# A block's matmuls reordered: the high weights of all four slabs, then the low weights of all four

**Profile.** How to read it: one execution, slowest core, us unless ns; L and a number is a source line. 1 busy time by engine, 2 the same in 40 slices (tenths; PEclk the granted TensorE clock), 3 DMA queues, 4 the chain that set the end, 5 groups by cost and what they waited for, 6 DMA issues and landing times.

```text
span 2345.3 us, 38634 instructions
## 1 busy us (share of the span) xinstructions
PE 2322.6 (99%) x14328; PEld 2043.4 (87%) x14328; DVE 1574.5 (67%) x1879; ACT 1177.4 (50%) x1563; POOL 133.5 (6%) x102
## 2 busy tenths in 40 slices
PE   9999999999999999999999999999999999999997
PEld 8888898888898888888888888888888888888886
DVE  7678768776768555788665666677655655655666
ACT  5445744466654444557555445544544544544542
POOL 0004012000012000000000000012000000000002
PEclk9999999999999999999999999999999999999999
DMA  7555555544446554455666555655665555655663
GB/s 249 172 171 171 168 168 183 174 162 162 153 158 200 196 188 158 160 186 178 195 188 188 188 188 179 197 188 175 193 197 187 189 190 182 192 191 181 189 194 119
DMA packets 117092, 424.88 MB, mean 181 GB/s; under 512 B 13343, under 2 KB 13623, under 8 KB 116968
## 3 DMA queue, kind: packets, MB, share of 16 engines
q1 hardware_dynamic: 114192, 415.29, 54.4%
q0 software_dynamic: 2112, 7.43, 1.0%
q10 hardware_dynamic: 664, 0.40, 0.1%
HBM read 420.88 MB, written 2.18 MB: 180 GB/s over the span
## 4 chain that ended last, share of the span: by engine, by line
PE 96%; DVE 2%; ACT 1%; issue 1%; DMA 0%; SPq 0%; DVEq 0%; ACTq 0%
PE GP L450 58%; PE GP L455 30%; PE GP L406 1%; PE PT L505 1%; PE GP L408 1%; PE GP L407 1%; PE OP L419 1%; PE LOG L526 1%; DVE WL L1107 1%; ACT WH L767 0%; DMA X<-x_dram 0%; PE LOG L580 0%; PE PT L419 0%; DVE S L1621 0%; DVE G L1173 0%
## 5 line engine op out<-in xcount | busy, mean ns | idle before, releaser
L1107 DVE TENSOR_TENSOR WL<-RAW,WH 128x1024 fp32r<-128x1024 f32 x784 | 976.0, 1255 | 645.8 <-ACT WH L767 642.4
L767 ACT ACTIVATE WH<-RAW 128x1024 fp32r<-128x1024 f32 x784 | 822.5, 1058 | 921.4 <-PE GP L455 864.6
L450 PE MATMUL GP<-H,WH 128*128 128x512 f32 x4064 | 1031.7, 396 | 0.2 <-DVE S L1137 0.2
L450 PEld LDWEIGHTS GP<-H,WH 128*128 128x128 f32 x4064 | 732.0, 189 | 141.8 <-issue 7.3
L455 PEld LDWEIGHTS GP<-H,WL 128*128 128x128 f32 x4064 | 554.6, 190 | 40.2
L455 PE MATMUL GP<-H,WL 128*128 128x256 f32 x4064 | 566.4, 282 | 0.0
L450 PE MATMUL GP<-G,WH 128*128 128x512 f32 x1792 | 448.8, 392 | 0.6 <-ACT WH L767 0.6
L450 PEld LDWEIGHTS GP<-G,WH 128*128 128x128 f32 x1792 | 322.3, 189 | 58.4 <-ACT WH L767 0.8
L455 PEld LDWEIGHTS GP<-G,WL 128*128 128x128 f32 x1792 | 244.5, 190 | 17.5
L455 PE MATMUL GP<-G,WL 128*128 128x256 f32 x1792 | 249.9, 282 | 0.0
L1129 DVE TENSOR_TENSOR S<-GP,LO 128x512 f32<-128x512 f32 (+1 forms) x145 | 99.3, 685 | 13.3 <-ACT LO L783 12.6
(11 more groups left out here) (231 smaller groups left out, 1221.4 us busy)
## 6 DMA issues: line engine op xcount, KB each, us to landing
RAW<-w_dram SPq DMA_DIRECT2D x784, 512.0 KB, 3.5
B<-bias_rows POOLq DMA_DIRECT2D x14, 512.0 KB, 4.7
X<-x_dram SPq DMA_DIRECT2D x4, 512.0 KB, 8.2
y_dram<-S SPq DMA_DIRECT2D x3, 512.0 KB, 2.8
y_dram<-S SPq DMA_DIRECT2D x2, 256.0 KB, 3.1
ONEHOT<-onehot_dram ACTq DMA_DIRECT2D x1, 148.5 KB
small<-small_dram ACTq DMA_DIRECT2D x1, 122.0 KB, 9.4
ident<-const_dram ACTq DMA_DIRECT2D x1, 64.0 KB
```

Of the source, the lines that this page charges most:

```text
L450: pe.matmul(ps[:, n], wh[:, k, n * P:(n + 1) * P], R2[:, k0 + 4 * j + k], start=(j == 0 and k == 0), stop=False, skip_group_check=True)
L767: act.activation(WH[:, slot], RAW[:, slot], ACT.Copy).then_inc(hi_ready, 1)
L1107: dve.tensor_tensor(WL[:, slot], RAW[:, slot], WH[:, slot].bitcast(F32), ALU.subtract)\
```

**Timings so far.**

- time, median of 3 runs: 2346.01 us (2344.64 to 2346.08)
- profiled execution, own time: 2347.12 us
- its span: 2345.3 us
- TensorE matmul, busy: 2322.6 us (99%)
- VectorE, busy: 1574.5 us (67%)
- ScalarE, busy: 1177.4 us (50%)
- DMA queue of the weights, share of 16 engines: 54.4%
- the chain that ended last: TensorE 96%, VectorE 2%, ScalarE 1%

**Task.**

```python
def even_layer(x, ...):
    h = rms_norm(x, norm_g) @ w_in
    ...
    return x + jnp.concatenate([py, dy], axis=-1) @ w_out

def odd_layer(x, ...):
    h = rms_norm(x, norm_g) @ w_in
    ...
    o = swa_sink_attention(q, k, v, sinks, rel_bias)
    return x + (jax.nn.silu(gate) * o) @ w_out

def second_block(x, ...):
        proj = h @ w_in[l]
        ...
        x = x + (g_a * y_a + g_b * y_b + g_c * y_c) @ w_out[l]
        h = rms_norm_2(x, norm_mlp_g[l])
        x = x + jnp.square(jax.nn.relu(h @ w_mlp_up[l])) @ w_mlp_down[l]
    return rms_norm_2(x, final_g)
```

**Patch.** In `gemm`, where neither the activations nor the tiles of the block are waited for slab by slab, TensorE runs the high matmuls of all slabs of the block and then the low matmuls of all of them. A new semaphore, `highs_used`, tells ScalarE that the high part of a slot is free; VectorE now waits for `subs_used` before it overwrites a low part. The four ticks of a block stand behind two slabs of high weights, behind four, behind two slabs of low weights, and behind four; ScalarE and VectorE place their ticks among the splits of the next block anew.

```diff
             def gemm(R2, nkt=NT, k0=0, ready=None, tiles=None, tick=None):
                 ps = halves_of(open_block())
-                for j in range(nkt // 4):
...
-                    slot = take_high()
...
-                    for k in range(4):
...
-                        for n in range(2):
-                            pe.matmul(ps[:, n], wh[:, k, n * P:(n + 1) * P], R2[:, k0 + 4 * j + k],
-                                      start=(j == 0 and k == 0), stop=False, skip_group_check=True)
-                    take_sub()
-                    for k in range(4):
-                        for n in range(2):
-                            mm = pe.matmul(ps[:, n, 1, :], wl[:, k, n * P:(n + 1) * P], R2[:, k0 + 4 * j + k, 0, :],
-                                           start=False, stop=(4 * j + k == nkt - 1), skip_group_check=True)
-                    mm.then_inc(subs_used, 1)
-                    sub.add()
-                    if tick:
-                        tick(j)
+                for group in [(j,) for j in range(nkt // 4)] if ready or tiles is not None else [range(nkt // 4)]:
+                    for i, j in enumerate(group):
...
+                        pe.wait_ge(hi_ready, sub.value + i + 1)
+                        wh = WH[:, (sub.base + i) % AHEAD].rearrange("p (k n) -> p k n", k=4)
+                        for k in range(4):
...
+                            for n in range(2):
+                                mm = pe.matmul(ps[:, n], wh[:, k, n * P:(n + 1) * P], R2[:, k0 + 4 * j + k],
+                                               start=(j == 0 and k == 0), stop=False, skip_group_check=True)
+                        mm.then_inc(highs_used, 1)
+                        if tick and j % 2:
+                            tick(j // 2)
+                    for j in group:
+                        wl = WL[:, take_sub()].rearrange("p (k n) -> p k n", k=4)
+                        for k in range(4):
+                            for n in range(2):
+                                mm = pe.matmul(ps[:, n, 1, :], wl[:, k, n * P:(n + 1) * P],
+                                               R2[:, k0 + 4 * j + k, 0, :], start=False,
+                                               stop=(4 * j + k == nkt - 1), skip_group_check=True)
+                        mm.then_inc(subs_used, 1)
+                        sub.add()
+                        if tick and j % 2:
+                            tick(2 + j // 2)
...
         # ScalarE, splits
-                        act.wait_ge(subs_used, sub.value - (AHEAD - 1))
+                        act.wait_ge(highs_used, sub.value - (AHEAD - 1))
                     act.activation(WH[:, slot], RAW[:, slot], ACT.Copy).then_inc(hi_ready, 1)
...
         # ScalarE, block_splits
-                splits(subs, tick)
+                if tick:
+                    splits(2)
+                    tick(0)
+                    splits(2)
+                    for j in range(1, 4):
+                        tick(j)
+                else:
+                    splits(subs)
                 leave_low(subs)
...
         # VectorE, splits
                     dve.wait_ge(hi_ready, sub.value + 1)
+                    if sub.i is not None or sub.base >= AHEAD:
+                        dve.wait_ge(subs_used, sub.value - (AHEAD - 1))
...
+            def block_splits(tick):
+                tick(0)
+                tick(1)
+                splits(2)
+                tick(2)
+                splits(2)
+                tick(3)
...
-                splits(4, lambda j: tick1(4 * b + j))
+                block_splits(lambda j: tick1(4 * b + j))
```

More of the change, by code:

```diff
@@ L345, in build @@
         hi_ready, lo_ready, subs_used = sem("hi_ready"), sem("lo_ready"), sem("subs_used")
+        highs_used = sem("highs_used")
         psum_free, lo_taken = sem("psum_free"), sem("lo_taken")
@@ L406, in three @@
                 pe.matmul(o, wh, r2[:, 0, :], start=start, stop=False, skip_group_check=True)
[L407 to L413, removed]
+                high = pe.matmul(o, wh, r2[:, 1, :], start=False, stop=False, skip_group_check=True)
+                return high, pe.matmul(o, wl, r2[:, 0, :], start=False, stop=stop, skip_group_check=True)
             def by_halves(o, w, r, start, stop):
@@ L436, in gemm @@
                 ps = halves_of(open_block())
-                for j in range(nkt // 4):
-                    if ready is not None:
-                        done, before, step = ready
-                        pe.wait_ge(done, before + step * (j + 1))
-                    slot = take_high()
-                    wh = WH[:, slot].rearrange("p (k n) -> p k n", k=4)
-                    wl = WL[:, slot].rearrange("p (k n) -> p k n", k=4)
-                    for k in range(4):
-                        if tiles is not None:
-                            pe.wait_ge(hl_ready, tiles + 4 * j + k + 1)
-                        for n in range(2):
-                            pe.matmul(ps[:, n], wh[:, k, n * P:(n + 1) * P], R2[:, k0 + 4 * j + k],
-                                      start=(j == 0 and k == 0), stop=False, skip_group_check=True)
-                    take_sub()
-                    for k in range(4):
-                        for n in range(2):
-                            mm = pe.matmul(ps[:, n, 1, :], wl[:, k, n * P:(n + 1) * P], R2[:, k0 + 4 * j + k, 0, :],
-                                           start=False, stop=(4 * j + k == nkt - 1), skip_group_check=True)
-                    mm.then_inc(subs_used, 1)
-                    sub.add()
-                    if tick:
-                        tick(j)
@@ new lines, in gemm @@
+                for group in [(j,) for j in range(nkt // 4)] if ready or tiles is not None else [range(nkt // 4)]:
+                    for i, j in enumerate(group):
+                        if ready is not None:
+                            done, before, step = ready
+                            pe.wait_ge(done, before + step * (j + 1))
+                        pe.wait_ge(hi_ready, sub.value + i + 1)
+                        wh = WH[:, (sub.base + i) % AHEAD].rearrange("p (k n) -> p k n", k=4)
+                        for k in range(4):
+                            if tiles is not None:
+                                pe.wait_ge(hl_ready, tiles + 4 * j + k + 1)
+                            for n in range(2):
[15 more added lines that the diff above has]
+                            tick(2 + j // 2)
@@ L478, in gemm_pair @@
                                 c = slice(m * P, (m + 1) * P)
-                                mm = three(halves[b][:, m], wh[:, k, c], wl[:, k, c], R2[:, kt],
-                                           start=(j == 0 and k == 0 and m % 2 == 0), stop=(j == 7 and k == 1))
+                                high, mm = three(halves[b][:, m], wh[:, k, c], wl[:, k, c], R2[:, kt],
+                                                 start=(j == 0 and k == 0 and m % 2 == 0), stop=(j == 7 and k == 1))
+                        high.then_inc(highs_used, 1)
                         mm.then_inc(subs_used, 1)
@@ L629, in _ @@
                             kt = 4 * half + 2 * g + k
-                            mm = three(ps[:, 2 * g + n], wh[:, g, k, c], wl[:, g, k, c], G2[:, kt],
+                            high, mm = three(ps[:, 2 * g + n], wh[:, g, k, c], wl[:, g, k, c], G2[:, kt],
                                        start=(k == 0 and n == 0), stop=(k == 1))
+                high.then_inc(highs_used, 1)
                 mm.then_inc(subs_used, 1)
@@ L707, in lru_gates @@
                         c = slice((4 * gate + n) * P, (4 * gate + n + 1) * P)
-                        mm = three(gate_sums(gate, n), WH[:, slot, c], WL[:, slot, c], XC2[:, 4 * half + n],
+                        high, mm = three(gate_sums(gate, n), WH[:, slot, c], WL[:, slot, c], XC2[:, 4 * half + n],
                                    start=(n % 2 == 0), stop=True)
+                high.then_inc(highs_used, 1)
                 mm.then_inc(subs_used, 1)
@@ L1429, in _ @@
             for b in range(16):
-                splits(4, lambda j: tick2(4 * b + j))
+                block_splits(lambda j: tick2(4 * b + j))
                 name = L2_ORDER[b // 2]
@@ L1548, in _ @@
             for b, t0 in enumerate(8 * u + 2 * k for u in (3, 5, 6, 4, 2) for k in range(4)):
-                splits(4, lambda j: tick3(4 * b + j))
+                block_splits(lambda j: tick3(4 * b + j))
                 times_rs(S[:, t0:t0 + 2, :])
```

**Forecast.** TensorE was taken to bound the kernel, with no matmul removed: a gain on the path of about 0, plus new attention waits of 0 to 6 us, likeliest 2 to 3, gave 2348 us, range 2337 to 2361.

**After the run.** The kernel needs nearly the same time, 0.19% less.

| | before | after |
|---|---|---|
| time, median | 2346.42 us | 2342.01 us |
| ratio, 95% interval | | 0.9981 (0.9975 to 0.9988) |
| span of the profiled execution | 2345.3 us | 2339.5 us |
| TensorE matmul, busy | 2322.6 us | 2312.5 us |

A forecast was written before the change was run, and what follows sets the result against it.

The forecast's parts named there:

- The step that failed first: In gemm's blocks on TensorE: no separate price for going from high to low weights; block stays 11.16 us, gain about 0.
- a hidden price of switching: On TensorE: a small hidden cost of switching weights, were there one, would pull the time below 2341 us; faster: 0.20.
- The second step, the new waits: In about six of 28 attention units, TensorE waits up to about 1 us for late exponentials: 0 to 6 us.
- the extra start after attention work: On TensorE: a high group after attention work takes 2.07 instead of 1.84 us, as often as before.
- the slack given to the other engines: On ScalarE and VectorE: high slots freed earlier and low weights allowed later only add to existing slack; gain about 0.

**Why the prediction was wrong.**

The forecast was 2348 us, no change or slightly slower; measured were 2342.0 us, 4.4 us faster than before. The number lay in the range of 2337 to 2361 us by luck: the reasoning had the direction wrong and missed both terms that made the result, a gain and a loss that partly cancel.

**The main cause of the gain.** Each time TensorE goes from the low matmuls (256 columns) back to the high ones (512 columns) it loses 20 ns, and the change removes three of four such returns in a block. Dense blocks of four slabs become 0.06 us shorter. With the order changed only in the blocks without ticks (ticks are the pieces of attention and other small work behind the slabs), the kernel took 2336.3 us, ratio 0.9961 (0.9947 to 0.9974). With twice as many returns in these blocks it took 2351.6 us (one execution) beside 2346.4, at 17 ns a return, though waits and semaphores were the same.

**The step that failed first** was "I see no separate price for going from high to low weights", by which a block would stay 11.16 us in any order and the gain be about 0. The prediction took the 1.84 us of eight high matmuls, 230 ns each, as what they cost in any order. The mean hid a slow start: 233, 236, 228, 233 and 231 ns, then 227. A sum of group times can't show such a price. The distances of single matmuls could, and so could a multiple: eight times the settled 226.7 ns is 1.81 us. 27 ns lost in the high group, less 7 gained in the low one, look like nothing in one slab and are 10 us in 166 blocks of four slabs. The prediction named a hidden price of switching as the way below 2341 us, but gave the likeliest case none.

On the distances, the Trainium skill's page "TensorE: Matmul & The Clock Gate", section "Back-to-back issue gap", puts an isolated matmul of N columns at N/2.4 + 2.5 ns at full clock, 216 ns for 512, and a sustained stream of weight loads and matmuls at about 131 ns. This trace does not agree with either: the settled distance was 226.7 ns, with a weight load for each matmul, and the measurement decides. The Trainium skill's statement there that weight load and matmul together set the distance is one that no run here tests by itself.

**The second step, the new waits, had the wrong place and mechanism.** Forecast were up to 1 us in about six attention units, because exponentials on ScalarE would not fit between two short ticks. They fitted: the trace shows ScalarE waiting for the transposes instead, and TensorE's waits for attention transposes are 0.6 us in all (0.9 before). What came was one wait of 7.5 us (1.8 before) at the preparation of keys and queries in the windowed layer. The new order on VectorE sets a tick with a long, dependent calculation ahead of the low parts, no weight slot comes free for 15.5 us (7.7 before), the loads stop, and ScalarE, whose program has the needed square behind four splits, reaches it late. In the 7.5 us of rest TensorE's granted clock fell to 0.50 (1.2 GHz), and 10 us passed at that level. Together that block lost 7.9 us. With only the low parts moved ahead of that tick the wait was 3.7 us and the kernel took 2338.8 us. So of the 5.7 us by which the wait had grown, VectorE's order accounts for 3.8; in what is left ScalarE waits 2.9 us for the queries, which VectorE then finishes behind the reciprocal root. With the new order in the blocks with ticks alone the kernel took 2349.4 us, slower than before.

By the Trainium skill's page "TensorE: Matmul & The Clock Gate", section "Loop structure matters more than you think", a long wait of TensorE for a load drops its clock to half. The trace agrees in kind: its wait of 7.5 us hung on late loads, and the granted clock fell to 0.50 in it.

**What held.** TensorE stayed the bound, no matmul was saved, the extra start after attention work (0.2 us) stayed, and the slack given to the other engines by itself bought nothing in the steady dense blocks: where they kept their order but freed their high slots early, 109 of 110 stayed as long as before.

**The sum.** In the traces the blocks without a special event, nearly all of them reordered, gave 9.9 us, the entry into the mixing stage 1.3 us and two blocks of the windowed layer 0.5 us, and the one block took back 7.9 us. The other 2.1 us by which the traces differ lie in the first blocks and at 135 us, where before was at half clock, and are not put down to the change. Why the return from 256 to 512 columns is slow is not settled: matmuls of 256 columns that alternate high and low weights keep 120.0 ns, which points to the number of columns and not to the weights, but no run changed the columns alone.

**What to carry to other kernels.**

Where one engine is full, look at the distances of single instructions around each change of form, not only at group times: 20 ns that fall away 520 times are 10 us. Grouping matmuls of one shape is worth such a price, but move the work of the other engines with care: what stands ahead of the instruction that frees a buffer delays loads and everything behind them. Here the dense part of the change alone (2336.3 us) was better than the whole (2342.0 us).

**What the runs showed of the hardware.**

- A return from matmuls of 256 columns to those of 512 costs 20 ns, spread over the first five (17 ns with groups of four). Matmuls of 256 columns that alternate between high and low weights show none (120 ns each).
- With 7.5 us of rest TensorE was at half clock for 10.2 us, with 3.7 us of rest for 6.8 us; in both cases the fall came during the rest. The length of the rest does not decide alone: at the same place the kernel before rested 1.8 us and kept its clock, and with only the dense blocks reordered TensorE rested 0.9 us and then had 3.4 us at half clock. Near 135 us the trace of before shows such a stretch without rest, right behind 64 matmuls of two columns.
